# A recurrence decay formed one job ahead, and gate/up products begun inside the first LayerNorm

**Profile.** One profiled execution on the slowest core, in us unless ns is written; L12 is line 12 of the kernel. 1 busy time (PEld: TensorE's weight loads), 2 busy tenths in 40 slices (PEclk: granted clock), 3 DMA queues, 4 the chain that ended last, 5 costly groups with the idle time before them and its releaser, 6 DMA issues.

```text
span 1583.1 us, 26329 instructions; the slowest of 8 cores (1561.0 to 1583.1 us)
## 1 busy us (share of the span) xinstructions
PE 1249.0 (79%) x8920; PEld 666.1 (42%) x8920; DVE 717.8 (45%) x1473; ACT 566.7 (36%) x894; POOL 211.2 (13%) x172
## 2 busy tenths in 40 slices
PE   1467777777767766599999886299999999889994
PEld 1243444444444442244444343244444444444443
DVE  0586775866767764522222267612221222114445
ACT  4233433434434332333333455332332222423333
POOL 0112322323223220022222012200000000000000
PEclk9988898898998978699999888599999999999995
DMA  9835052250330525322221713352221211643211
GB/s 280 276 94 157 11 157 77 86 162 30 134 131 35 192 91 16 30 74 67 66 69 67 266 54 120 112 176 72 81 75 60 72 37 37 202 159 107 67 52 69
DMA packets 80226, 163.05 MB, mean 103 GB/s; under 512 B 19808, under 2 KB 42464, under 8 KB 70368
## 3 DMA queue, kind: packets, MB, share of 16 engines
q1 hardware_dynamic: 80096, 161.36, 32.5%
HBM read 134.09 MB, written 27.26 MB: 102 GB/s over the span
## 4 chain that ended last, share of the span: by engine, by line
PE 58%; DVE 14%; issue 10%; DMA 9%; ACT 7%; DVEq 1%; POOL 1%; ACTq 0%; SPq 0%; POOLq 0%
PE PS L337 43%; PE PS L565 9%; DVE arena L753 5%; DVE arena L752 5%; DMA arena<-wada 2%; PE PS L461 2%; ACT arena L587 2%; DMA arena<-wd 2%; DMA arena<-spT 2%; DVE arena L758 2%; DMA arena<-xT 1%; DMA arena<-win 1%; ACT arena L638 1%; PE PS L528 1%; DVE arena L757 1%
## 5 line engine op out<-in xcount | busy, mean ns | idle before, releaser
L337 PE MATMUL PS<-arena 128*128 128x512 bf16 (+1 forms) x4320 | 880.8, 364 | 95.7 <-DVE arena L752 30.7
L337 PEld LDWEIGHTS PS<-arena 128*128 128x128 bf16 x4320 | 393.3, 101 | 525.7 <-issue 170.9
L752 DVE TENSOR_TENSOR arena<-arena,PS 128x512 bf16<-128x512 f32 (+3 forms) x230 | 174.6, 763 | 269.9 <-PE PS L337 247.8
L753 DVE SCALAR_TENSOR_TENSOR arena<-arena,PS 128x128 f32<-128x128 f32 (+1 forms) x336 | 137.0, 409 | 202.3 <-ACT arena L699 102.4
L753 DVE SCALAR_TENSOR_TENSOR arena<-PS,arena 128x512 f32<-128x512 f32 (+2 forms) x146 | 98.4, 685 | 185.2 <-PE PS L565 104.8
L565 PE MATMUL PS<-arena 128*128 128x512 bf16 (+1 forms) x880 | 178.3, 363 | 1.2 <-DVE arena L752 0.7
L740 ACT ACTIVATE arena<-PS 128x512 f32<-128x512 f32 (+1 forms) x110 | 58.5, 533 | 220.6 <-PE PS L337 220.6
L587 ACT ACTIVATE arena<-arena 128x2048 bf16<-128x2048 f32 (+2 forms) x68 | 117.1, 1728 | 53.0 <-DMA arena<-wd 12.5
L565 PEld LDWEIGHTS PS<-arena 128*128 128x128 bf16 x880 | 81.3, 103 | 83.0 <-issue 10.4
L752 DVE TENSOR_TENSOR arena<-arena 128x17 f32<-128x17 f32 (+9 forms) x206 | 78.9, 383 | 46.7 <-ACT arena L679 22.1
L713 ACT ACTIVATE arena<-arena 128x512 bf16<-128x512 f32 (+1 forms) x80 | 44.8, 560 | 148.6 <-DVE arena L753 126.6
(11 more groups left out here) (70 smaller groups left out, 815.7 us busy)
## 6 DMA issues: line engine op xcount, KB each, us to landing
arena<-wada SPq DMA_DIRECT2D x24, 1024.0 KB, 10.4
arena<-wgu SPq DMA_DIRECT2D x22, 1024.0 KB, 5.0
arena<-win SPq DMA_DIRECT2D x18, 1024.0 KB, 11.1
arena<-xT SPq DMA_DIRECT2D x8, 2048.0 KB, 15.5
arena<-wd SPq DMA_DIRECT2D x16, 704.0 KB, 4.5
nhs<-arena SPq DMA_DIRECT2D x8, 1024.0 KB, 5.6
arena<-wmb SPq DMA_DIRECT2D x8, 1024.0 KB, 5.1
x1s<-arena SPq DMA_DIRECT2D x4, 2048.0 KB, 7.9
```

The source lines that it names most:

```text
L337: i = e.matmul(out, lhsT=wv[:, k, col:col + 128], rhs=act[:, k, c0:c0 + n], start=k == 0, stop=k == kc - 1)
L752: TT = lambda out, in0, in1, op: e.tensor_tensor(out=out, in0=in0, in1=in1, op=op)
L753: STT = lambda out, in0, sc, in1, op0, op1: e.scalar_tensor_tensor(out=out, in0=in0, scalar=sc, in1=in1, op0=op0, op1=op1)
```

**Old kernel.**

| | us |
|---|---|
| median of 3 runs | 1584.34 (1580.51 to 1589.86) |
| the profiled execution's own time | 1584.74 |
| its span, slowest core (core 5) | 1583.1 |
| spans of the 8 cores | 1561.0 to 1583.1 |
| mean granted TensorE clock of the cores | 0.890 to 0.910 |
| TensorE busy (matmul) | 1249.0 (79%) |
| VectorE busy | 717.8 (45%) |
| ScalarE busy | 566.7 (36%) |
| GpSimd busy | 211.2 (13%) |

**Reference program.**

```python
# per layer (DEPTH = 1); x_prompt (8, 2048, 1024), x_sample (128, 8, 1024), w_* shared by both
mod = silu(c) @ w_ada + b_ada
sh1, sc1, g1, sh2, sc2, g2 = split(mod, 6)
u = x * (1 + sc1) + sh1
z = u @ w_in      # -> z_pool (512), z_q, z_f, z_i, z_og, z_ga, z_gb (1024 each)
y_pool = pool_mixer(z_pool, ...)             # trailing means, 4 windows, grouped linear map
# HGRN2, 8 heads of 128, in chunks of 64 tokens:
f = lb + (1 - lb) * sigmoid(z_f); k = 1 - f; q = silu(z_q); v = z_i
b = cumsum(log f) in the chunk; qd = q*exp(b); kd = k*exp(-b); kt = k*exp(b_last - b)
o = tril(qd @ kd^T) @ v + qd @ S             # scores, then outputs
S = exp(b_last) * S + kt^T @ v               # state update, chunk after chunk
y_hgrn = o * rsqrt(mean(o*o) + 1e-6) * hgrn_norm_w * silu(z_og)
merged = sigmoid(z_ga) * (y_pool @ w_a) + sigmoid(z_gb) * (y_hgrn @ w_b)
x = layer_norm(ALPHA * x + g1 * (merged @ w_out))
h = x * (1 + sc2) + sh2
x = layer_norm(ALPHA * x + g2 * ((silu(h @ w_gate) * (h @ w_up)) @ w_down))   # D_FF = 2816
```

**Change tried.** Names as in the code: `pf`, `pq`, `pg`, `pv` count finished projections, `kt` decayed keys, `am` masks, `st` state updates, `os` squares, `y` normed products, `xo` evicted output tiles, `at` gate products.

- The decay projection, its tanh and the affine step run for job i+1 while job i's query, gate and value are projected; VectorE does the scans of a job before the mask of the job before it. ScalarE copies transposed keys before tanh.
- Row sums leave the three-bank ring for a column range of bank 4. The lag to the normed product is 9 jobs in place of 8.
- The 15 dependent rsqrt steps of a head are given out one after each state update of the following jobs, and drained where the job number is 3 modulo 5.
- SyncE issues the units of a later head sooner in its program.
- 16 of the 110 gate/up steps (all with 512 columns) run between and behind the output projection steps, with their activations and products. The output projection uses two banks in place of four, both LayerNorm sums share bank 4, the buffers AT, TF and WD are placed anew, and TF has two buffers in place of four.

```diff
--- before.py
+++ after.py
@@ -151,21 +151,34 @@
         TS1 = carve_at(x2_off + 12288 + 8192, 1024, F32)
...
+        late_off = yhg_off + 64 * 1024
+        AT, S_off = [], late_off + 12 * 1024
+        for u in range(22):
+            row = []
+            for ti in range(4):
+                if u >= 6:
+                    off = yhg_off + (16 * ti + u - 6) * 1024
+                elif u >= 4:
+                    off = late_off + (4 + 2 * ti + u - 4) * 1024
+                elif ti == 3:
+                    off = late_off + u * 1024
+                else:
+                    off = x2_off + (4 * ti + u) * 1024
+                row.append(carve_at(off, 512, BF16))
+            row.append(carve_at(S_off + u * 256, 128, BF16))
+            AT.append(row)
+        spare_off = S_off + 22 * 256
+        assert spare_off + 3 * 1024 <= x2_off
+        tf_off = x2_off + 12288 + 8192 + 4096
+        TF = [carve_at(tf_off + i * 2048, 512, F32) for i in range(2)]
+        WD = [carve_at(x2_off + 12288 + i * 2816, 1408, BF16) for i in range(4)]
...
@@ -250,18 +263,20 @@
         NRING = 3
+        LAGY = 9
         for i in range(8):
             ring("mod", i, "modt", i + 1)
-        for it in range(NJ + 9):
+        ring("f", 0, "th", 1)
+        for it in range(NJ + LAGY + 1):
             if it < NJ:
-                ring("f", it, "th", it + 1)
                 ring("q", it, "qs", it + 1)
+            if it + 1 < NJ:
+                ring("f", it + 1, "th", it + 2)
+            if it < NJ:
                 ring("g", it, "sg", it + 1)
                 ring("v", it, "vt", it + 1)
-            if 0 <= it - 2 < NJ:
-                ring("rs", it - 2, "rsc", it - 1)
-            if 0 <= it - 8 < NJ:
-                ring("rb", it - 8, "y", it - 7)
+            if 0 <= it - LAGY < NJ:
+                ring("rb", it - LAGY, "y", it - LAGY + 1)
             if it < NJ and it % 5 == 4:
@@ -280,8 +295,22 @@
             freed[UI[("wo", u)]] = ("out", 40)
-        for u in range(22):
-            freed[UI[("gu", u)]] = ("ff", 2 * 5 * (u + 1))
+
+
+        FO = [(u, ti) for ti in range(2) for u in range(2)] + [(0, 2), (1, 2)]
+        FO += [(u, ti) for u in (2, 3) for ti in range(3)] + [(u, 3) for u in range(4)] + [(u, 4) for u in range(4)]
+        FSTEP = {}
+        for f, o in enumerate((19, 22, 27, 30, 40, 40, 41, 42, 43, 44, 45, 46, 47, 48, 49, 50)):
+            FSTEP.setdefault(o, []).append(f)
+        NEARLY = 16
+        FSET = [1] * 4 + [f % 2 for f in range(4, NEARLY)]
+        FO += [(u, ti) for u in range(4, 22) for ti in range(5)]
+        FSET += [f % 4 for f in range(NEARLY, 110)]
+        FPREV, before = [], {}
+        for f in range(110):
+            FPREV.append(before.get(FSET[f]))
+            before[FSET[f]] = f
+            freed[UI[("gu", FO[f][0])]] = ("ff", 2 * f + 2)
         names = ["cst", "sml", "ctl", "bad", "wpl", "setup", "sct", "wpgc", "co", "mod", "modt", "modx", "cast", "xi0", "xi1", "u", "us",
@@ -353,6 +382,8 @@
                     e.wait_ge(s["kc"], i)
+                if i >= 2:
+                    e.wait_ge(s["rsc"], i - 1)
                 pkb = PS[4][:].bitcast(BF16).rearrange("p (a b) -> p a b", a=8)
@@ -412,10 +443,11 @@
                 nt = TILES[HJ[i][1]][1] // 128
-                bk = rbank("rs", i)
                 e.wait_ge(s["os"], i + 1)
+                if i:
+                    e.wait_ge(s["rsc"], i)
                 for ti in range(nt):
-                    m = e.matmul(bk[:, ti:ti + 1], lhsT=OSQ[:, ti * 128:(ti + 1) * 128], rhs=ONESB[:, 0:1], start=True, stop=True)
+                    m = e.matmul(PS[4][:, 256 + ti:257 + ti], lhsT=OSQ[:, ti * 128:(ti + 1) * 128], rhs=ONESB[:, 0:1], start=True, stop=True)
                 m.then_inc(s["rs"], 1)
@@ -432,26 +464,33 @@
                 mods(i)
-            for it in range(NJ + 9):
+            def decay_in(i):
+                h, t = HJ[i]
+                c0, n = TILES[t]
+                bk = rbank("f", i)
+                unit_ready(UI[("q", h)])
+                if h == 0:
+                    e.wait_ge(s["u"], t + 1)
+                mm8(bk[:, :n], v3(wslot(UI[("q", h)]), 8), 128, UT, c0, n, s["pf"])
+
+            decay_in(0)
+            for it in range(NJ + LAGY + 1):
                 i = it
...
                     c0, n = TILES[t]
-                    wq, wv_ = UI[("q", h)], UI[("v", h)]
-                    qf, vo = v3(wslot(wq), 8), v3(wslot(wv_), 8)
-                    if h == 0:
-                        e.wait_ge(s["u"], t + 1)
-                    bk = rbank("f", i)
-                    unit_ready(wv_)
-                    mm8(bk[:, :n], qf, 128, UT, c0, n, s["pf"])
+                    qf, vo = v3(wslot(UI[("q", h)]), 8), v3(wslot(UI[("v", h)]), 8)
+                    mm8(rbank("q", i)[:, :n], qf, 0, UT, c0, n, s["pq"])
                 if 0 <= it - 1 < NJ:
                     scores(it - 1)
-                if i < NJ:
-                    mm8(rbank("q", i)[:, :n], qf, 0, UT, c0, n, s["pq"])
+                if i + 1 < NJ:
+                    decay_in(i + 1)
                 if 0 <= it - 1 < NJ:
...
                 if i < NJ:
-                    mm8(rbank("g", i)[:, :n], vo, 128, UT, c0, n, s["pg"])
+                    bk = rbank("g", i)
+                    unit_ready(UI[("v", h)])
+                    mm8(bk[:, :n], vo, 128, UT, c0, n, s["pg"])
                 if 0 <= it - 2 < NJ:
@@ -462,8 +501,8 @@
                     sums(it - 2)
-                if 0 <= it - 8 < NJ:
-                    spread(it - 8)
+                if 0 <= it - LAGY < NJ:
+                    spread(it - LAGY)
                 if i < NJ and t == 4:
...
@@ -528,29 +567,38 @@
                         i.then_inc(s["lnb"], 1)
+            def gate_up(f):
+                u, ti = FO[f]
+                c0, n = TILES[ti]
+                unit_ready(UI[("gu", u)])
+                if FPREV[f] is not None:
+                    e.wait_ge(s["at"], FPREV[f] + 1)
+                if u < 4:
+                    e.wait_ge(s["ht"], 8 * ti + 8)
+                wv = wslot(UI[("gu", u)])
+                b0 = 2 * FSET[f]
+                mm8(PS[b0][:, :n], v3(wv[:, 0:1024], 8), 0, HT, c0, n, s["ff"])
+                mm8(PS[b0 + 1][:, :n], v3(wv[:, 1024:2048], 8), 0, HT, c0, n, s["ff"])
+
             e.wait_ge(s["mrg"], 40)
             steps = ln_steps(0, "pair")
-            for o in range(max(steps) + 1):
+            for o in range(51):
                 if o < 40:
...
                     unit_ready(UI[("wo", 3)])
-                    if o >= 4:
-                        e.wait_ge(s["xo"], o - 3)
-                    mm8(PS[o % 4][:, :n], v3(wslot(UI[("wo", j // 2)]), 8), (j % 2) * 128, MRG, c0, n, s["out"])
+                    if o >= 2:
+                        e.wait_ge(s["xo"], o - 1)
+                    mm8(PS[o % 2][:, :n], v3(wslot(UI[("wo", j // 2)]), 8), (j % 2) * 128, MRG, c0, n, s["out"])
                 for part in steps.get(o, []):
                     ln_part(0, part)
-            e.wait_ge(s["ht"], 40)
+                if o == 40:
+                    e.wait_ge(s["xo"], 40)
+                for f in FSTEP.get(o, []):
+                    gate_up(f)
             e.wait_ge(s["lnx"], 20)
-            for f in range(110):
-                u, (c0, n) = f // 5, TILES[f % 5]
-                unit_ready(UI[("gu", u)])
-                if f >= 4:
-                    e.wait_ge(s["at"], f - 3)
-                wv = wslot(UI[("gu", u)])
-                b0 = 2 * (f % 4)
-                mm8(PS[b0][:, :n], v3(wv[:, 0:1024], 8), 0, HT, c0, n, s["ff"])
-                mm8(PS[b0 + 1][:, :n], v3(wv[:, 1024:2048], 8), 0, HT, c0, n, s["ff"])
+            for f in range(NEARLY, 110):
+                gate_up(f)
             e.wait_ge(s["at"], 110)
...
@@ -623,28 +671,37 @@
             e.wait_ge(s["setup"], 5)
+            def decay_f(i):
+                h, t = HJ[i]
+                n = TILES[t][1]
+                e.wait_ge(s["pf"], i + 1)
+                if i >= 2:
+                    e.wait_ge(s["kt"], i - 1)
+                e.activation(out=FA[i % 2][:, :n], in_=PS[RI[("f", i)] % NRING][:, :n], func=AF.Tanh, scale=0.5).then_inc(s["th"], 1)
+                e.wait_ge(s["th"], i + 1)
+                if i >= 2:
+                    e.wait_ge(s["rr"], i - 1)
+                e.activation(out=FF[i % 2][:, :n], in_=FA[i % 2][:, :n], func=AF.Identity, scale=C1[:, h:h + 1], bias=C0[:, h:h + 1]).then_inc(s["fa"], 1)
+
+            decay_f(0)
             for it in range(NJ + 2):
                 i = it
+                if 0 <= it - 2 < NJ:
+                    state_copies(it - 2)
                 if i < NJ:
...
                     n = TILES[t][1]
-                    e.wait_ge(s["pf"], i + 1)
-                    if i >= 2:
-                        e.wait_ge(s["kt"], i - 1)
-                    e.activation(out=FA[i % 2][:, :n], in_=PS[RI[("f", i)] % NRING][:, :n], func=AF.Tanh, scale=0.5).then_inc(s["th"], 1)
```

(122 more changed lines are left out.)

**Outcome.** Run time went down by 5.8%.

| | before | after |
|---|---|---|
| median, us | 1582.42 (4 runs, 1580.38 to 1589.86) | 1493.52 (4 runs, 1483.98 to 1499.05) |
| the profiled execution, us | 1584.74 | 1483.98 |
| its span, slowest core, us | 1583.1 | 1482.4 |
| TensorE busy, us (share) | 1249.0 (79%) | 1233.4 (83%) |
| VectorE busy, us (share) | 717.8 (45%) | 708.4 (48%) |

The time after is 0.9424 of that before, 95% interval 0.9365 to 0.9483: 89 us less by the medians. In some executions the cores of one die show a lower clock and the time is some per cent longer; times and ratios here leave these out. The engines do the same work as before (8920 matmuls in both). In the profiled executions TensorE's idle time fell by 85 us (334.1 to 249.0), and its busy time by 16 us for the same matmuls.

The account below looks back on a forecast made before the run. The prediction took TensorE and VectorE waiting for each other to bound the head loop, and a full TensorE the gate/up stage. 1584 - 50 + 2 - 38 = 1498 us, 8 in 10 between 1458 and 1540.

Parts of the forecast that it names:

- Step 1: Head loop: with the decay a job ahead, half to two thirds of VectorE's 93 us of waits go, 50 us off.
- Step 2: Head loop, SyncE's sooner issue of weight units: the prediction gave it no term.
- Step 3: Head loop, rsqrt steps spread over the following jobs: no term for a gain; the prediction only allowed for these steps.
- The ninth job of lag: Tail of the head loop: the longer lag adds part of one short job, about 2 us.
- Step 4: First LayerNorm and gate/up: sixteen early pairs take out 55 us, less 12 us of products and 5 us of banks: 38 us.
- the loop term: Head loop: 50 us off for VectorE's shorter waits, 2 us added at the tail for the ninth lag.
- the gate/up term: First LayerNorm and gate/up: 38 us net from sixteen gate/up steps run early.
- The strongest case for slower: Three-bank ring still delays matrix products, scans gain nothing, LayerNorm gives back its 38 us: near 1600 us; slower 0.03.

**Why the total was right though two of its terms were not.**

**The main cause.** The head loop gave 73 us of the 99 us by which the profiled executions differ (89 us by the medians), and it took two of the change's parts to do so: the decay formed one job ahead, and the weight units issued ahead of the state transfers. With both undone the head stage took 586.1 us, with only the sooner loads 563.7, with only the decay ahead 559.9, with both 516.8 (589.4 before the change), so 20.7 us come only from the two together. Beside these two parts, spreading the rsqrt steps gave 13.7 us of the stage, and the row sums outside the bank ring nothing (1.1 us in the stage, 1490.7 us in all against 1493.5). The early gate/up steps gave another 24 us in the first LayerNorm and gate/up.

**Step 1, the waits that the decay ahead removes: right for two of three.** The prediction said that VectorE's waits for scores, squares and the decay activation, 93 us between 100 and 560 us, would go and that half to two thirds of them would be gained, 50 us. The waits for scores and for the decay activation went; the wait for squares stayed at 20.9 of 28.9 us, and 26 us of new waits came, for state products and the query activation. All waits of VectorE together fell from 109 to 62 us. With only this part undone the three waits were back at 94 us and the head stage took 46.9 us longer. The size was met only because the units came sooner as well: on the old order of loads the same part was worth 26.2 us.

**Step 2, the loads: missing from the sum, and this is the step that failed.** The prediction gave the sooner unit loads no term. With nothing but the loads put back in their old order the kernel took 1530.1 us, and the head stage 43.1 us more. The wait was there to be read in the trace of before: GpSimd waited 137.5 us between 100 and 560 us for weight units, all of it in eleven waits of up to 20 us. It looked harmless, since GpSimd was busy only 13% of the span and TensorE waited for its scaled queries just 15.2 us. But GpSimd makes these behind that cast in its program. As long as VectorE itself was late with the decay, much of the delay was hidden behind it: with both parts undone TensorE waited 17.8 us for the scaled queries, with the decay ahead and the loads late 34.5 us, and with the loads sooner not at all. SyncE's program is the root: the unit's issue stood behind a state store, which waits for the head's last state update, and a state load, which waits for that store. The Trainium skill says the same of such waits (DMA: Bandwidth & Descriptors, section "Anatomy of one DMA — SWDGE (gpsimd) path"): a semaphore wait happens at the issuing sequencer, before dispatch. The trace agrees: in the kernel with the loads in their old order the store, the load and the unit went out at 374.2, 379.4 and 380.2 us, and the cast began at 390.9.

**Step 3, the rsqrt steps: missing too, and small.** They had no term, and gave 13.7 us beside the other two parts; with the decay ahead and the sooner loads both undone, what is left of the loop's changes was worth 3.3 us (586.1 against 589.4 us), no more than noise. In one piece and with the sooner loads the 15 dependent steps took 4.0 to 4.4 us, 2.7 us of it busy, so 12 us of idle in eight heads. Put between state updates, which depend on each other as well, each can fill the time that the other waits; that this is the 13.7 us is argued from the sizes and not shown. The ninth job of lag stayed in every kernel tried, so its 2 us were not measured.

**Step 4, the early gate/up: right direction, too large by 14 us.** The prediction took 55 us (16 steps of 3.4 us) out of the full stage and charged 17 us of VectorE and bank costs: 38 us. Measured, 23.6 us, and 23.9 with this part undone. The work is not free when it is moved; it is worth the TensorE idle that it fills less what it holds up. Before, TensorE stood nearly idle for 22 us between the last output eviction (1005.0 us) and the first gate/up matmul (1027.4). Twelve of the sixteen steps stand behind a wait for that eviction, as the output projection's banks serve them; they fill just this stretch, 21.4 us (from the last eviction to w_down 349.4 us without early steps, 328.0 with all sixteen behind the projection; these and the next are means of the cores). The other four run inside the projection and save 13.7 us more (314.3), which is their full duration, but hold up the LayerNorm chain by 8.6 us, where the prediction charged four products 3 us; the two banks cost 2.7 us (119.9 to 122.6 us from merge to last eviction), not 5. 21.4 + 13.7 - 8.6 - 2.7 = 23.8 us. The idle before the last eviction, half of the 45 us that the prediction counted in its window, stays in part: 920 to 940 us still has TensorE busy only 8.6 of 20 us.

**The sum.** 1498 us were forecast and 1493.5 measured, and that they lie so close is luck. By the stages of the profiled executions the loop term was too small by 25 us (48 for 73), the gate/up term too large by 14 us, and stages that weren't forecast to change gave some 3 us. That makes 1484 us, which the profiled execution took; the median of the four lies 9.5 us above it, and in which stage is not shown.

**The strongest case for slower** was that the gate projection would wait for the normed product through the three-bank ring, 1.5 us in each of 40 jobs, near 1600 us, a time that it did not add up from terms. Such waits were there, but few. In the changed kernel, 100 to 500 us:

```profile
PE PS L366 <- DVE arena L816: 16.1, 7, 6.7
```

The wait of 6.7 us is another, for the input of the sample tile. The other six stand before a gate projection, one a head, 9.4 us in all; before the change there were six such waits too, 18.4 us in all. With the row sums put back as a sixth user of the ring the time was the same, 1490.7 us.

**The clock, which the prediction left out.** The granted clock is 0.57 in the hole at 920 to 940 us and 1.00 from 1000 us on, which are the two levels 1.2 and 2.4 GHz mixed and the upper one. In the head stage TensorE spent 142 us at the lower level before and 94 us after, and was busy 401.9 us before and 373.2 us after for the same 3900 matmuls (means of the cores). So 29 of the stage's 73 us are shorter matmuls and not shorter waits: matmuls of 512 columns follow each other after 0.43 us at the lower level and after 0.216 us at the upper. With both parts undone TensorE was busy 401.7 us in this stage, so this came with the same two parts. The Trainium skill (TensorE: Matmul & The Clock Gate, section What's actually happening) has the same two levels, half rate after idle and full rate after work; by that rule, which this trace bears out, closing idle stretches also quickens the matmuls behind them. In the first LayerNorm and gate/up nothing came of it: TensorE was busy 411 us there before and after, and the hole that is left makes the 32 matmuls behind it last 0.31 us each in place of 0.215, 3 us in all.

**What to carry to other kernels.**

Before an overlap is priced, look at what every engine waits for, those with a low busy share too: an engine that casts weights and also makes an operand of the critical loop passes a late load on, and the issuing engine's program shows why the load is late. Two such delays that hide each other have to be removed together, so undo parts singly and jointly (a table of two by two) before the gain is shared out. Idle time of TensorE that goes away also shortens its matmuls, so count its busy time per stage before and after, and not the waits alone. Work moved into an idle stretch is worth the idle that it fills, not its own duration; ask which semaphore lets it start, and whether that lies before or behind the hole.

**What the runs showed of the hardware that was not expected.**

A VectorE instruction whose operands all lie in SBUF, and that begins while a GpSimd instruction runs, ends only behind it. So did all 41 such instructions before the pool stage of the changed kernel (core 6). In the timeline of the changed kernel (start, duration), GpSimd's multiply of the state and one of its casts, and under them what VectorE did in the same moments:

```profile
345.83 3.64 POOL L1213 TENSOR_TENSOR arena<-arena 128x2048 f32<-128x2048 f32 x1
...
333.08 1.88 POOL L1223 CAST arena<-arena 128x2048 bf16<-128x2048 f32 x1
```

```profile
346.30 0.75 DVE L817 SCALAR_TENSOR_TENSOR arena<-PS,arena 128x512 f32<-128x512 f32 x1
347.03 0.68 DVE L816 TENSOR_TENSOR arena<-arena,PS 128x512 bf16<-128x512 f32 x1
347.83 2.72 DVE L873 TENSOR_TENSOR_SCAN arena<-arena 128x512 f32<-128x512 f32 x1
...
333.46 1.54 DVE L816 TENSOR_TENSOR arena<-arena 128x17 f32<-128x17 f32 x1
```

The scan, 1.22 us elsewhere, took 2.72: it ended at 350.55 us, 1.08 us after GpSimd's multiply (349.47). The rsqrt step of 17 columns, 0.17 us elsewhere, took 1.54 and ended with the cast, at 335.0 us. The two instructions that read PSUM as well kept their usual 0.75 and 0.68 us in the middle of the multiply, and the 32 products of 512 columns that lie in SBUF but began just before GpSimd's instruction kept 0.68 us. The Trainium skill states it so (SBUF — State Buffer, section SBUF: two separate sides): VectorE instructions with two SBUF inputs and GpSimd share a port pair that is an exclusive lock, held for the whole instruction by the one that starts first. The mean of the 40 scans that begin a job rose from 1063 to 1325 ns with the change, 10 us in all; the slowest took 1.23 us before and 3.28 us after.

The rsqrt steps pay most. The 120 of them kept VectorE busy for 21.4 us in all in the kernel with each head's steps in one piece and the loads sooner, where none was held up; for 39.8 us in the changed kernel, where the spread steps meet GpSimd's casts (15 held up); and for 42.0 us before (18 to 19 held up; means of the cores). So the spreading gains its 13.7 us although it costs 18 us of VectorE's time, and steps placed clear of the casts might gain more; that was not tried. The prediction had no term for any of this.
